# Linear attention's scores: two heads in one product, with the scaled queries in blocks with zeros

### Which function is being tuned?

```python
cum = jnp.cumsum(g, axis=3)
mid = cum[:, :, :, CHUNK // 2:CHUNK // 2 + 1, :]
a = jnp.einsum('bhnid,bhnjd->bhnij', q * jnp.exp(cum - mid), k * jnp.exp(mid - cum))
o_intra = jnp.einsum('bhnij,bhnje->bhnie', jnp.where(causal, a, 0.0), v)
...
o_inter = jnp.einsum('bhnid,nbhde->bhnie', q * jnp.exp(cum), prev)
o = o_intra + o_inter
```

### What was edited?

`Q2` gets one more axis and twice the size. For each pair and kind it is now a block of 128 partitions by 128 columns: the first head's queries in the upper left quarter, the second head's in the lower right one, and zeros, written once by GpSimd, in the others. One product of 128 rows and 128 columns so gives both heads' scores. The banks now hold a pair of heads each, by blocks of tokens, and VectorE's copies read them in that order.

```diff
--- before.py
+++ after.py
@@ -235,7 +235,7 @@
     parted_at = cursor[0]
     RB = own("rstd_rows", [P, SEQ])
     QC = own("own_sums", [P, NP, 2, CHUNK])
-    QG, Q2 = own("gla_q", [P, NP, CHUNK]), own("gla_q_scaled", [P, NP, 2, CHUNK])
+    QG, Q2 = own("gla_q", [P, NP, CHUNK]), own("gla_q_blocks", [P, NP, 2, 2, CHUNK])
     XO = own("x_own_gained_t", [P, ND, CHUNK])
 
     XI_IN = at("x_own_t_in", [P, ND, CHUNK], cursor[0])
@@ -471,6 +471,7 @@
             nc.gpsimd.affine_select(out=causal_f[:], in_=causal_f[:], compare_op=ALU.is_ge, fill=0.0, base=CHUNK,
                                     pattern=[[1, CHUNK]], channel_multiplier=-1).then_inc(s_const, 1)
             nc.gpsimd.memset(QBD[:], 0.0).then_inc(s_const, 1)
+            nc.gpsimd.memset(Q2[:], 0.0).then_inc(s_const, 1)
             nc.gpsimd.iota(iota[:], [[1, NCAND]], base=0, channel_multiplier=0,
                            allow_small_or_imprecise_dtypes=True).then_inc(s_iota, 1)
 
@@ -639,19 +640,18 @@
 
 
 
-            pe.wait_ge(s_kq, 2)
-            for par in range(2):
-                pe.wait_ge(*ps.is_free(f"gla_s{par}"))
-                r = slice(par * GLA_DK, (par + 1) * GLA_DK)
-                for m in range(NP):
-                    o = ps.at(f"gla_s{par}")[:, m * SEQ // 2:(m + 1) * SEQ // 2]
-                    for t in range(NT - 1):
-                        mm(o[:, t * CHUNK:(t + 1) * CHUNK], KG[r, m, tok[t]], Q2[r, m, 0, :], start=True, stop=True)
-                    for kind in range(2):
-                        a = OWN - CHUNK + kind * CHUNK
-                        last = mm(o[kind * CHUNK:(kind + 1) * CHUNK, (NT - 1) * CHUNK:NT * CHUNK], KG[r, m, a:a + CHUNK],
-                                  Q2[r, m, kind, :], start=True, stop=True)
-                last.then_inc(*ps.made(f"gla_s{par}"))
+            pe.wait_ge(s_kq, 3)
+            for m in range(NP):
+                pe.wait_ge(*ps.is_free(f"gla_s{m}"))
+                o = ps.at(f"gla_s{m}")[:]
+                both = [Q2[:, m, kind, :, :].rearrange("p h t -> p (h t)") for kind in range(2)]
+                for t in range(NT - 1):
+                    mm(o[:, tok[t]], KG[:, m, tok[t]], both[0], start=True, stop=True)
+                for kind in range(2):
+                    a = OWN - CHUNK + kind * CHUNK
+                    last = mm(o[kind * CHUNK:(kind + 1) * CHUNK, tok[NT - 1]], KG[:, m, a:a + CHUNK], both[kind],
+                              start=True, stop=True)
+                last.then_inc(*ps.made(f"gla_s{m}"))
 
             pe.wait_ge(s_kqh, 2)
             pe.wait_ge(s_kql, 2)
@@ -667,8 +667,8 @@
             halves("og1", U_OG + 1, X2)
 
 
-            for par in range(2):
-                pe.wait_ge(*ps.was_read(f"gla_s{par}"))
+            for m in range(NP):
+                pe.wait_ge(*ps.was_read(f"gla_s{m}"))
             for k in range(2):
                 for t in range(NT):
                     pe.wait_ge(*ps.was_read(("gv", k, t)))
@@ -1214,11 +1214,15 @@
             scaled(KT[:, 3, :], "ak3")
             dve.wait_ge(s_chain_a, 6)
             dve.wait_ge(*ps.was_read("gq_t"))
-            V_.tensor_tensor(Q2[:], QG[:].unsqueeze(2).broadcast_to([P, NP, 2, CHUNK]), QC[:], ALU.mult).then_inc(s_kq, 1)
+            dve.wait_ge(s_const, 8)
+            for par in range(2):
+                r = slice(par * GLA_DK, (par + 1) * GLA_DK)
+                V_.tensor_tensor(Q2[r, :, :, par, :], QG[r].unsqueeze(2).broadcast_to([GLA_DK, NP, 2, CHUNK]), QC[r],
+                                 ALU.mult).then_inc(s_kq, 1)
             for m in range(NP):
                 dve.wait_ge(*ps.was_read(f"gk{m}"))
             V_.tensor_tensor(KG[:], KG[:], L[:], ALU.mult).then_inc(s_kq, 1)
-            dve.wait_ge(s_kq, 2)
+            dve.wait_ge(s_kq, 3)
             V_.memset(AT[:, :, (NT - 1) * CHUNK:NT * CHUNK], 0.0).then_inc(s_at0, 1)
             dve.wait_ge(s_const, 6)
             V_.tensor_copy(causal[:], causal_f[:]).then_inc(s_at0, 1)
@@ -1246,14 +1250,14 @@
                 value_rows("gv", 0, t)
             low(8)
             dve.wait_ge(s_at0, 2)
-            for par in range(2):
-                name = f"gla_s{par}"
+            past = (NT - 1) * CHUNK
+            for m in range(NP):
+                name, heads = f"gla_s{m}", slice(2 * m, 2 * m + 2)
                 dve.wait_ge(*ps.is_full(name))
-                s = ps.at(name)[:].rearrange("p (m i) -> p m i", m=NP)
-                past = (NT - 1) * CHUNK
-                V_.tensor_copy(AT[:, par::2, 0:past], s[:, :, 0:past])
-                V_.copy_predicated(AT[:, par::2, past:past + CHUNK], causal[:].unsqueeze(1).broadcast_to([P, NP, CHUNK]),
-                                   s[:, :, past:past + CHUNK]).then_inc(*ps.read(name))
+                s = ps.at(name)[:].rearrange("p (t h i) -> p h t i", t=NT, h=2)
+                V_.tensor_copy(AT[:, heads, 0:past].rearrange("p h (t i) -> p h t i", t=NT - 1), s[:, :, 0:NT - 1, :])
+                V_.copy_predicated(AT[:, heads, past:past + CHUNK], causal[:].unsqueeze(1).broadcast_to([P, 2, CHUNK]),
+                                   s[:, :, NT - 1, :]).then_inc(*ps.read(name))
 
             dve.wait_ge(s_biased, 2 * HP)
             for h in range(HP):
```

### What does the profiler show before the change?

One profiled execution on the slowest core, in us unless ns is written; L12 is line 12 of the kernel. 1 busy time (PEld: TensorE's weight loads), 2 busy tenths in 40 slices (PEclk: granted clock), 3 DMA queues, 4 the chain that ended last, 5 costly groups with the idle time before them and its releaser, 6 DMA issues.

```text
span 386.6 us, 4603 instructions; the slowest of 8 cores (381.1 to 386.6 us)
## 1 busy us (share of the span) xinstructions
PE 316.1 (82%) x1588; PEld 222.5 (58%) x1588; DVE 247.3 (64%) x676; ACT 128.0 (33%) x240; POOL 132.3 (34%) x110
## 2 busy tenths in 40 slices
PE   4989999999999997998646899477995566666695
PEld 2768789989999987894212374122661222222284
DVE  1553958773543684657688566885679866887514
ACT  3477294722735341431022001124000303330063
POOL 3210840450404190233433533444233442334004
PEclk9988998869889987999999999989999999999997
DMA  6998954708598892799999999999999999999600
GB/s 134 288 334 262 347 187 132 262 2 227 209 287 287 248 297 109 243 322 331 337 343 345 342 342 345 331 330 316 338 333 342 335 337 346 333 339 324 219 2 27
DMA packets 18406, 104.52 MB, mean 270 GB/s; under 512 B 2512, under 2 KB 3664, under 8 KB 6992
## 3 DMA queue, kind: packets, MB, share of 16 engines
q0 software_dynamic: 9504, 67.11, 51.4%
q1 hardware_dynamic: 8880, 37.12, 31.1%
HBM read 103.96 MB, written 0.26 MB: 270 GB/s over the span
## 4 chain that ended last, share of the span: by engine, by line
PE 45%; DMA 25%; DVE 18%; ACT 5%; issue 3%; SPq 3%; POOL 1%; DVEq 0%; POOLq 0%; ACTq 0%
DMA expert_row<-uv,expert 19%; PE bank L820 7%; DVE expert_row L1431 5%; PE bank L558 4%; PE bank L560 4%; PE bank L559 4%; DMA w_raw<-weights 4%; PE bank L772 4%; PE bank L570 3%; PE bank L571 3%; DMA expert_row<-uv,last_expert_parts 2%; DVE diag L1436 2%; PE bank L581 2%; DVE hit L1409 2%; PE bank L547 2%
## 5 line engine op out<-in xcount | busy, mean ns | idle before, releaser
L820 PE MATMUL bank<-expert_row,diag 128*128 128x512 f32 x256 | 124.4, 614 | 54.2 <-DVE diag L1436 53.4
L519 POOL DMA_INDIRECT expert_row<-uv,expert x62 | 73.1, 1180 | 128.8 <-PE bank L820 107.4
L820 PEld LDWEIGHTS bank<-expert_row,diag 128*128 128x128 f32 x256 | 44.5, 191 | 125.3 <-issue 123.9
L1431 DVE SCALAR_TENSOR_TENSOR expert_row<-expert_row,xf 128x1024 f32<-128x1024 f32 x64 | 78.1, 1221 | 27.2 <-DMA expert_row<-uv,expert 26.9
L1057 ACT ACTIVATE gelu<-acts 128x1 f32<-128x1 f32 x64 | 13.0, 203 | 151.0 <-DVE expert_row L1431 150.9
L480 POOL TENSOR_TENSOR w_low<-w_raw,w_high 128x2048 fp32r<-128x2048 f32 x6 | 28.4, 4731 | 78.5 <-ACT w_high L882 78.5
L1436 DVE TENSOR_SCALAR diag<-dup,gelu,gate 128x128 f32<-128x128 f32 x64 | 27.7, 433 | 27.1 <-ACT gelu L1057 25.7
L558 PE MATMUL bank<-w_high,xg_t_high 128*128 128x256 f32 x128 | 37.8, 295 | 0.0
L559 PE MATMUL bank<-w_low,xg_t_high 128*128 128x256 f32 x128 | 37.2, 291 | 0.0
L560 PE MATMUL bank<-w_high,xg_t_low 128*128 128x256 f32 x128 | 37.2, 291 | 0.0
L882 ACT ACTIVATE w_high<-w_raw 128x2048 fp32r<-128x2048 f32 x14 | 26.6, 1910 | 15.7 <-PE bank L560 10.0
(11 more groups left out here) (254 smaller groups left out, 529.6 us busy)
## 6 DMA issues: line engine op xcount, KB each, us to landing
w_raw<-weights SPq DMA_DIRECT2D x20, 1024.0 KB, 9.2
x_t<-x_t SPq DMA_DIRECT2D x8, 256.0 KB, 9.2
x_rows<-x SPq DMA_DIRECT2D x4, 512.0 KB, 14.3
w_raw_mixed<-weights SPq DMA_DIRECT2D x2, 1024.0 KB, 5.9
w_raw<-weights SPq DMA_DIRECT2D x4, 256.0 KB, 8.0
w_ple<-w_ple SPq DMA_DIRECT2D x2, 512.0 KB, 5.5
keys_t<-keys_t SPq DMA_DIRECT2D x1, 1024.0 KB, 6.4
w_raw_row<-weights SPq DMA_DIRECT2D x1, 1024.0 KB, 8.4
```

The costliest lines, as they stand in the source:

```text
L519: nc.gpsimd.indirect_dma_start(row[j % RING][:], None, ins["uv"], bass.IndirectOffsetOnAxis(ap=expert[:, j:j + 1], axis=0)).then_inc(s_row ...
L820: last = mm(acc[half][:], diag[j % DIAGS][:], row[j % RING][:, D + half * SEQ:D + (half + 1) * SEQ], start=False, stop=(j == PAIRS - 1))
L1431: V_.scalar_tensor_tensor(out=u, in0=u, scalar=1.0, in1=XF[:], op0=ALU.mult, op1=ALU.mult, accum_out=acts[:, j:j + 1]).then_inc(s_dot, 1)
```

### What were the times without the change?

| | |
|---|---|
| median of 3 runs | 388.17 us (387.53 to 390.63) |
| the profiled execution | 388.42 us |
| span of its cores | 381.1 to 386.6 us, the slowest (core 7) shown |
| TensorE busy with products | 316.1 us (82%) |
| VectorE busy | 247.3 us (64%) |
| ScalarE busy | 128.0 us (33%) |
| GpSimd busy | 132.3 us (34%) |
| chain that ended last, by engine | TensorE 45%, DMA 25%, VectorE 18%, ScalarE 5% |
| granted TensorE clock, core 7, 66 to 75 us | 0.81 |
| the same, 75 to 81 us | 0.72 |
| the same, 81 to 101 us | 0.88 |

### What happened to the run time?

Change in run time: -0.54%.

The kernel after took 386.52 us (median of 15 runs) against 388.17 us before (15 runs). The ratio is 0.9946 with a 95% interval of 0.9919 to 0.9972, that is 2.1 us less (0.0054 x 388.17), between 1.1 and 3.1 us. Each kernel ran now and then at a lower clock and some 11 to 16 us longer; the medians hold those runs, the ratios leave them out.

The account below looks back on a forecast made before the run. The prediction took TensorE to bound the kernel where the change acts. Halving the score instructions counted 2.3 us off, with VectorE's additions and GpSimd's clearing costing nothing, from 388.17 us before to 385.8 us, range 383.2 to 388.6.

Parts of the forecast that it names:

- the halved instruction count: Linear attention's score products on TensorE: 20 of 40 instructions go, saving 2.1 to 2.4 us, counted as 2.3.
- The bound of 0.112 us for each: Score products left on TensorE: at most 0.112 us per instruction, 2.2 us for 20, perhaps 1.9.
- the low clock would only cover other products: TensorE at the score products: the low-clock stretch moves to other products, so 2.3 us saved, not 3.4.
- The feared opposite: TensorE's clock: denser products make it drop earlier or longer; one more low stretch costs 3 us, ending at 389.
- VectorE's additions are off the path: Scaled queries on VectorE: two instructions, about 0.4 us more, costing nothing; operands were ready 7.6 us before TensorE took them.

### Why was the prediction right, and where its steps were wrong?

**The time.** Forecast was 385.8 us, 2.4 less than before, with 76% on a change within 1%. It took 386.52 us, ratio 0.9946 (0.9919 to 0.9972). Direction, range and size were right; two of the steps behind them were wrong and a third was mis-sized. In the part of the kernel that changed, the instructions saved 0.4 us less than the 2.3 us counted, the clock gave 1.55 us that were not counted, and a new wait took 0.97 us: together 0.2 us. That the size came out so near is luck.

**The main cause of the gain.** TensorE bounds this part of the kernel, and the change shortens its time there in two ways. From the first of the linear attention's score products to the first product of its output, the cores' median is 24.09 us before and 21.58 after. With 20 instructions in place of 40, these products take 2.37 us instead of 4.28 at full clock: 1.91 us. And the clock does not fall any more: 1.55 us, the difference between cores with and without a fall when the old products were kept and only VectorE's part was changed (24.04 to 24.09 us on five cores, 22.52 and 22.53 on two). A new wait gives back 0.97 us, by what went when it was taken away (21.58 to 20.61 us). The sum, 1.91 + 1.55 - 0.97 = 2.49, meets the 2.51 of the traces.

**Right: the halved instruction count, less its size.** The forecast said that 2.1 to 2.4 us go, from 4 x (0.82 + 0.26) us to at most 20 x 0.112 = 2.2. It was 1.91. The bound of 0.112 us for each, taken from the products of probabilities and values, was too low: the new stage takes 2.37 / 20 = 0.119. In a row of one form it holds (with each product made twice, twelve instructions took 1.34 us). What the sum lacked are the changes of form: from 128 weight columns to 64 the next instruction starts 0.20 us later instead of 0.11, and after the change back the first two start 0.20 and 0.21 us later.

**Wrong: that the low clock would only cover other products.** The forecast took the fall, which cost the slowest core 1.2 us within the stage, as something that comes at its own time and would only slow other products. It belongs to these products. With the old products of 64 rows the clock fell on 7 of 8 cores, and on 6 of 8 when only VectorE's part of the change was made, in which case the kernel took 1.0002 of the time before. With 128 rows it fell there on none of 32 cores in four kernels: merged, merged with the mask's copy early, merged and made twice, and not merged but padded with zeros. The last comes nearest to isolating it: 40 instructions of 64 columns as before, 4.20 us long, only with zeros in the other 64 rows, had the clock at 1.00 on all eight cores from 70 to 90 us and took 383.70 us against 385.24 (ratio 0.9968, 0.9946 to 0.9989). The order of the outputs in the bank changed with it and was not tried alone. The Trainium skill, "TensorE: Matmul & The Clock Gate", section "What's actually happening", says that the clock is set by how busy the PE has been recently. By busy time alone the trace does not agree: before, TensorE was busy for 20.00 of 20.00 us on core 1 and yet had a mean clock of 0.91, while with the merged products and the mask's copy early it was busy for 20.00 of 20.00 us on core 1 at 1.00; the measurement decides, and it says that the rows in use count. The feared opposite, that denser products bring the clock down, did not come in any of these runs.

**Wrong: that VectorE's additions are off the path.** The scaled queries did take 0.87 us in place of 0.42, and TensorE did not wait for them. But what followed on VectorE came 0.56 us later, and that was enough to start the small copy of the causal mask 0.59 us after GpSimd's subtraction rather than within 0.02 us of its start: 0.13 us became 4.26 us on core 0, ending 0.06 us behind GpSimd. The low part of the attention's queries then came 10.75 us after the start of the scaled queries on core 0, not 9.24, and the short stage met it: TensorE waited 0.36 to 1.00 us on every core. With the old, longer stage the same late queries cost nothing (ratio 1.0002); with the mask's copy moved ahead it took 0.19 us, the low part came after 9.37 us on core 0, the stage with its wait fell from a median of 3.36 us to 2.37, and the kernel took 0.9936 of the time before. The forecast had looked at the two operands that the change touches, and not at what stands behind them on the same engine. The Trainium skill, "SBUF — State Buffer", section "SBUF: two separate sides", says that GpSimd and some of VectorE's instructions share a pair of ports as "an exclusive lock, not a bandwidth split", held for the whole instruction by whichever starts first. The trace of the kernel after agrees: the copy ended with GpSimd's instruction. In the kernel before, GpSimd's record starts 0.02 us ahead of a copy that took 0.13 us, too close to tell by it which came first.

**What stays open.** Of what the traces show in that stretch, not all reached the end: 2.5 us of it gave 2.1 after, 3.5 gave 2.5 with the copy early (24.09 - 20.61, and 0.0064 x 384.99), 1.7 gave 1.5 with each product made twice, 1.6 gave 1.2 with the zeros alone. The intervals are about 1 us to each side, so this may be chance; no run isolates it. Why a change between products with 128 and with 64 weight columns costs TensorE 0.04 to 0.10 us at each start was not tried either.

### What carries over to other kernels?

Products that use only 64 of TensorE's 128 rows can cost twice, as they did here: in their number and in the clock of what comes behind them. Look at the granted clock right behind such a stage, and try filling the rows, even with zeros. When an engine gains an instruction, look at everything behind it on that engine up to the next handover: here 0.56 us moved a small copy into another engine's long instruction, where it took 4 us more, and 1.5 us of it reached the next handover. When the bottleneck gets shorter, work out the slack of its next inputs anew against the new length.

### What did the runs show of the hardware?

- A stage of 40 instructions of TensorE, 4.3 us long, was followed or met by a fall of the clock to the level of 1.2 GHz for some us when they used 64 rows (13 of 16 cores in two kernels), and not when they used 128 rows, half of them multiplied by zeros (4.2 us long, 0 of 8 cores).
- A VectorE copy of 64 columns from SBUF to SBUF took 0.13 us when it began within 0.02 us of GpSimd's subtraction and 4.26 us when it began 0.59 us after it, ending 0.06 us behind it. A MEMSET of VectorE (0.27 us) and its products that read PSUM (1.20 us for four) kept their time beside the same GpSimd instruction.
- F32 instructions with 128 weight columns started 0.112 us apart in a row of one form, with 64 or 128 rows and 64 or 128 columns alike. From a group with 128 weight columns to one with 64 the next start came 0.20 us later; after the change back the first two came 0.15 and 0.16 us later with 64 columns, 0.20 and 0.21 us with 128.
